# Six pairs of rounded slots, four more raw slots, and a rounding lead of five chunks in a hybrid decoder layer

## The edit

The pairs become six from `WO0 + 1` on, and `more_a`, four raw slots, takes their place from the point where the mixer's values are done. `LEAD` goes from 7 to 5, and the four early cuts in `first_steps` move accordingly.

```diff
@@ -121,13 +121,14 @@
 SQUARED = [sum(e[0] in ("xs", "ms") for e in RING[:r + 1]) for r in range(NRING)]
 RAW = 6
 HL = 4
-HL_ALL = 8
+HL_ALL = 6
 HL_MORE0 = WO0 + 1
-LEAD = 7
+LEAD = 5
 MORE_K, MORE_V = 4, 4
 MORE = MORE_K + MORE_V
 MORE_K0 = RPOS[("w", MEMK0 + 8)]
 MORE_V0 = RPOS[("w", WO0 + 8)]
+MORE_A = 4
 MORE_M = 4
 MORE_M0 = RPOS[("w", UP0 + 14)]
 
@@ -137,7 +138,7 @@
     slots, uses, before = [], [], []
     n = RAW
     for r in range(NRING):
-        n += {MORE_K0: MORE_K, MORE_V0: MORE_V, MORE_M0: MORE_M}.get(r, 0)
+        n += {MORE_K0: MORE_K, MORE_V0: MORE_V + MORE_A, MORE_M0: MORE_M}.get(r, 0)
         slots.append(next((s for s in range(n) if s not in slots), None))
         if slots[r] is None:
             slots[r] = slots[r - n]
@@ -302,10 +303,10 @@
             pe.append(("YN",))
             ew.append(("YN",))
         if m >= KT - 2:
-            cut_chunk(WO0 + (1, 3)[m - (KT - 2)])
+            cut_chunk(WO0 + (1, 2)[m - (KT - 2)])
     for i in range(MT):
         unit(("MV", 0, i))
-        cut_chunk(WO0 + (5, 6)[i])
+        cut_chunk(WO0 + (3, 4)[i])
     return pe, ew
 
 
@@ -394,6 +395,7 @@
             pt = sbt("pt", [P, 2, NT, 4 * TOK], F32R)
             pc_h, pc_l = sbt("pc_h", [P, NT, 16], F32R), sbt("pc_l", [P, NT, 16], F32R)
         w_h2, w_l2 = sb("w_h2", [P, HL_ALL - HL, CH], F32R), sb("w_l2", [P, HL_ALL - HL, CH], F32R)
+        more_a = sb("more_a", [P, MORE_A, CH])
         with in_turn() as sbt:
             sel = sbt("sel", [P, 528 + CPACK - 16], F32R)
             r_row = sbt("r_row", [P, SEQ + MEM])
@@ -438,7 +440,7 @@
             return vec[:, k:k + 1]
 
 
-        landed = [sem(f"landed{s}") for s in range(RAW + MORE + MORE_M)]
+        landed = [sem(f"landed{s}") for s in range(RAW + MORE + MORE_A + MORE_M)]
         half_landed = [sem(f"half_landed{n}") for n in range(len(HALVED))]
         rounded, split, used = sem("rounded"), sem("split"), sem("used")
         vec_landed, const_landed, own_landed, ownt_landed = (sem(n) for n in (
@@ -509,8 +511,10 @@
         def entry(r):
 
             s = SLOT[r]
-            return (raw[:, s, :] if s < RAW else more[:, s - RAW, :] if s < RAW + MORE else
-                    more_m[:, s - RAW - MORE, :])
+            for ring in (raw, more, more_a, more_m):
+                if s < ring.shape[1]:
+                    return ring[:, s, :]
+                s -= ring.shape[1]
 
         def entry_landed(eng, r):
             eng.wait_ge(landed[SLOT[r]], 16 * USE[r])
```

## The program it belongs to

```python
def reference(x, mem, ...):                      # x (1, 512, 1024), mem (1, 256, 1024), float32
    h = x
    h = h + hybrid_mixer(rmsnorm(h, g_mix), w_in, ...)            # 8 forgetting + 8 block-sparse heads, then y @ w_out
    h = h + memory_cross_attention(rmsnorm(h, g_cross), rmsnorm(mem, g_mem), w_q_mem, w_kv_mem, w_o_mem)
    h = h + conv_glu_ffn(rmsnorm(h, g_ffn), w_up, conv_w, conv_b, w_down)   # d_ff 2816
    return rmsnorm(h, g_final)

def memory_cross_attention(a, mem_n, w_q, w_kv, w_o):
    q = a @ w_q; k, v = split(mem_n @ w_kv)      # 4 heads of 256
    return (softmax(q k^T / 16) v) @ w_o

def conv_glu_ffn(a, w_up, conv_w, conv_b, w_down):
    g, u = split(a @ w_up)
    gc = conv_b + sum(conv_w[j] * shifted(g, j) for j in range(3))
    return (silu(gc) * u) @ w_down
```

## The kernel as it stood

| | |
|---|---|
| time, median of 3 runs | 335.51 us (335.13 to 335.8) |
| the profiled execution's time | 336.44 us |
| its span on the slowest core | 334.7 us |
| PE busy | 317.5 us (95%) |
| DVE busy | 238.4 us (71%) |
| ACT busy | 208.4 us (62%) |
| stream moved | 76.31 MB, mean 228 GB/s |
| `w_l` cuts, VectorE | 1220 to 1221 ns each |
| `w_h` rounding, ScalarE | 1050 to 1053 ns each |

### One profiled run, no edit

The page is one execution under the profiler, slowest core; times in us unless marked ns, Lnnn a source line. Parts: engine busy times, 40 slices in busy tenths (PEclk is TensorE's granted clock), DMA queues, the critical chain, the costliest instruction groups (busy, mean ns, idle before and its releaser), DMA issues.

```text
span 334.7 us, 5002 instructions; the slowest of 8 cores (330.5 to 334.7 us)
## 1 busy us (share of the span) xinstructions
PE 317.5 (95%) x1775; PEld 242.1 (72%) x1775; DVE 238.4 (71%) x452; ACT 208.4 (62%) x369; POOL 31.4 (9%) x69
## 2 busy tenths in 40 slices
PE   8699979999999999999999999999999999999880
PEld 6378369899888689999995776995456556765630
DVE  2535758664678756567669978866498899959884
ACT  3665365646663445445549593665799999867742
POOL 3005910010010202302100000000000000000000
PEclk9799997999999999999999999999999999999997
DMA  6999772441643382149696999999999999999911
GB/s 132 306 302 342 232 251 65 127 127 23 228 127 125 92 284 71 61 122 301 204 275 226 279 329 320 309 302 244 286 340 312 339 337 330 304 325 326 337 48 31
DMA packets 21653, 76.31 MB, mean 228 GB/s; under 512 B 2427, under 2 KB 2555, under 8 KB 21629
## 3 DMA queue, kind: packets, MB, share of 16 engines
q1 hardware_dynamic: 21549, 75.73, 71.8%
q0 software_dynamic: 80, 0.26, 0.4%
HBM read 75.72 MB, written 0.26 MB: 227 GB/s over the span
## 4 chain that ended last, share of the span: by engine, by line
PE 71%; DMA 14%; ACT 6%; DVE 5%; issue 2%; SPq 1%; ACTq 0%; DVEq 0%
PE bank L1504 18%; PE bank L1505 17%; PE bank L1506 17%; DMA more<-stream 12%; PE bank L1537 6%; ACT w_h L526 3%; DMA raw<-stream 3%; PE bank L1548 2%; DVE w_l L532 2%; PE bank L1803 2%; PE bank L1804 1%; PE bank L1611 1%; PE bank L1612 1%; PE bank L1872 1%; ACT g_c L1026 1%
## 5 line engine op out<-in xcount | busy, mean ns | idle before, releaser
L532 DVE TENSOR_TENSOR w_l<-raw,w_h 128x1024 fp32r<-128x1024 f32 x55 | 66.1, 1221 | 16.3 <-ACT w_h L526 15.8
L526 ACT ACTIVATE w_h<-raw 128x1024 fp32r<-128x1024 f32 x55 | 56.3, 1050 | 4.8 <-DMA raw<-stream 2.8
L532 DVE TENSOR_TENSOR w_l<-more,w_h 128x1024 fp32r<-128x1024 f32 x40 | 47.8, 1220 | 11.8 <-ACT w_h L526 11.8
L526 ACT ACTIVATE w_h<-more 128x1024 fp32r<-128x1024 f32 x40 | 41.1, 1053 | 5.7 <-DMA more<-stream 4.9
L1504 PE MATMUL bank<-w_h,x_l 128*128 128x256 f32 x128 | 37.8, 295 | 2.1 <-DVE w_l L532 2.1
L1505 PE MATMUL bank<-w_l,x_h 128*128 128x256 f32 x128 | 36.8, 288 | 0.0
L1506 PE MATMUL bank<-w_h,x_h 128*128 128x256 f32 x128 | 36.7, 287 | 0.0
L1504 PE MATMUL bank<-w_h,a_l 128*66 128x512 f32 x72 | 33.3, 463 | 0.2 <-DVE a_l L1316 0.2
L1505 PE MATMUL bank<-w_l,a_h 128*66 128x512 f32 x72 | 28.3, 393 | 0.0
L1506 PE MATMUL bank<-w_h,a_h 128*66 128x512 f32 x72 | 28.3, 393 | 0.0
L1504 PEld LDWEIGHTS bank<-w_h,x_l 128*128 128x128 f32 x128 | 25.0, 196 | 3.3 <-DVE w_l L532 2.3
(11 more groups left out here) (233 smaller groups left out, 714.4 us busy)
## 6 DMA issues: line engine op xcount, KB each, us to landing
raw<-stream SPq DMA_DIRECT2D x77, 512.0 KB, 8.6
more<-stream SPq DMA_DIRECT2D x50, 512.0 KB, 10.3
more_m<-stream SPq DMA_DIRECT2D x12, 512.0 KB, 12.8
raw<-stream SPq DMA_DIRECT2D x6, 256.0 KB, 6.9
cst<-consts SPq DMA_DIRECT2D x1, 364.5 KB, 10.2
h<-own SPq DMA_DIRECT2D x1, 264.0 KB
xot<-own_t SPq DMA_DIRECT2D x1, 264.0 KB, 9.8
k_s<-g_final POOLq DMA_DIRECT2D x1, 256.0 KB, 5.7
```

The costliest lines, as they stand in the source:

```text
L526: nc.scalar.activation(cut_slot(c)[0], entry(r), ACT.Copy).then_inc(rounded, 1)
L532: nc.vector.tensor_tensor(o_l, entry(r), o_h.bitcast(F32), ALU.subtract).then_inc(split, 1)
```

## Forecast, written ahead of the run

From 140 us on TensorE's own work was taken to bound the kernel. New waits of 12.5 us, less 2.3 us vanishing at the end, left about 10 us: 345.5 us predicted, range 340.0 to 348.5.

## Timing with the edit

Slower: a run takes 5.4% more time than it did.

The changed kernel took 354.31 us (median) against 335.65 us for the kernel before: a ratio of 1.0539, 95% interval 1.0503 to 1.0575. It is slower, as forecast, but by 18.7 us where about 10 were forecast, and outside the range. One of its six executions, at 384.0 us, was in a slow state, with the cores of one die at a lower clock; the ratio is that of the other five, whose median is 354.2 us. The profiled execution took 354.18 us, with a span of 352.4 us on its slowest core, core 3.

The account below looks back on a forecast made before the run.

Parts of the forecast that it names:

- The waits: Output projection to the gated blocks: TensorE waits for eight late cuts, WO0+7, MEMV1, WQ0, WQ0+1, WQ0+4, WQ0+7, MEMV2, UP0+3, and MEMV2+1.
- the chunk after the seventh: MEMV2+1, cut behind the minimum over scores like MEMV2: TensorE was to wait 0.4 us for it.
- Sum 12.5 us: Total of the new TensorE waits for cuts from the output projection on, taken as their whole cost: 12.5 us.
- The relief at the end: Down projection, 314 to 323 us: five waits for a remainder, 2.3 us together, vanish as the stream gets further ahead.
- 3 us of slack: Later blocks, after block 0: some 3 us of slack and no new wait.
- The other side: VectorE, freed of two early cuts, reaches the steps between sooner; waits vanish, 333.3 us; faster by over 0.2%: chance 0.04.

## Review

### Why the prediction had the direction right and the size wrong

**The main cause.** VectorE cuts the remainder of each weight chunk some chunks ahead of its use, at places fixed in its program. A lead of 5 chunks instead of 7 slides these cuts two places down, behind steps that wait for TensorE, some of them by way of ScalarE, and VectorE takes its work strictly in order. TensorE then waits for the cuts, and its clock is lowered after the waits. With the lead alone changed, the buffers left as they were, the kernel took 353.1 us against 333.7; with all buffers of the change and the cuts put back to nearly their old places it took 335.8. The Trainium skill, "PSUM — Partial Sum Buffer", section "Engine vs sequencer instructions", says that VectorE's queue is strictly first in, first out. The trace agrees: VectorE stood idle for 4.64 us with a cut of 1.21 us, whose chunk TensorE needed next, behind the minimum it was waiting to take.

**The waits: right, one by one.** The prediction followed each displaced cut along the rows of before and gave TensorE waits of 0.6, 2.1, 0.8, 1.2, 1.1, 2.0, 2.0 and 2.3 us, and 0.4 for the chunk after the seventh, 12.5 in all. Measured: 0.67, 2.06, 0.85, 0.88, 0.96, 2.08, 2.00 and 2.45, none for that last one, 12.0 in all. The method, reading which step a cut now stands behind and what that step waits for, needs no model: the old trace has every duration.

**The step that failed: "Sum 12.5 us" as the whole price of the waits.** It priced a wait as its idle time and put the clock at nothing. Four times on the slowest core the granted clock fell to half, 1.2 GHz, soon after a wait of 2.0 to 2.5 us, and no wait was longer. With throwaway matmuls put into the four longest waits the clock stayed at 1.00 through the stage, and the time fell from 353.5 to 348.7 us on one chip, with the order of the cuts unchanged: 4.8 us that the sum lacked. The Trainium skill, "TensorE: Matmul & The Clock Gate", Part 1, says that throttled is the default state of TensorE's clock and that activity releases it. The trace agrees in kind: 0.83, 0.85, 0.81 and 0.83 in four stretches of 10 us that hold or follow waits, 1.00 there before, and 1.00 again with the waits filled.

**A second term of that sum was small by 1.8 us.** The waits listed as 12.0 us lengthened their stage by 13.8 us at a full clock. The listed idle time starts at the modelled end of the matmul before, which lies behind the start of the next one: ahead of the wait of 2.06 us the matmuls start 0.23 us apart but are listed with 0.39, so that wait costs 0.16 us more than listed. Over eight waits that would be 1.3 of the 1.8 us; the rest was not followed up.

**The relief at the end: read from one core, and hardly there in the time.** The forecast took off 2.3 us of waits in the down projection. They are gone, and on the core that had them the stage was 2.3 us longer than after the change. But the seven other cores had only 0.3 to 1.3 us of such waits before, and the next slowest core was 0.8 us behind the slowest, so no more than that could come off the kernel's time in that execution. With the waits filled and the clock at 1.00 the kernel still took 14.5 us more than the kernel before beside it, although its stage grew by only 13.8: hardly any of the 2.3 us is seen in the time. Nor do the waits need the four slots to go: with the lead alone they are gone on the slowest core too, with 0.9 us left on another, and with the buffers and the cuts early 0.3 us is left.

**No slack was missed elsewhere.** The gated blocks were forecast to have 3 us of slack and no new wait; they take 55.2 us before and after on the slowest cores.

So the 18.7 us are, within the noise, 13.8 for the waits and 4.8 for the clock behind them, with hardly any relief to see, where the forecast had 12.5, nothing, and 2.3 off. The direction was not luck: the waits alone, found one by one ahead of the run, outweighed all that could be saved.

**The other side** that the prediction named, VectorE reaching the steps between sooner so that the waits vanish and 333.3 us are left (335.5 less 2.3 is 333.2), did not come about: those steps wait for TensorE's results, as the 4.64 us before the minimum show, so VectorE cannot reach them sooner.

**Still open:** with all buffers of the change and the cuts in nearly their old places the kernel took 2.2 us more than the kernel before; 0.7 of it is in the stage from the output projection to the gated blocks, about 1.4 was not located. A candidate, not shown, is the down projection: from its first chunk to its last it takes 22.5 us on every core with six pairs, and 21.7 on six of eight cores with eight pairs and the short lead.

### What to carry to other kernels

When work ahead is issued by place in an in-order engine's program, its lead is not a number of chunks but the list of steps that it stands in front of. Before shortening it, write down for each displaced piece the step that it now stands behind, and whether that step waits for the engine that needs the piece. And where TensorE was busy throughout and now starts to wait, price the clock as well as the idle time: here 12 us of listed waits cost 15 to 19 us of the stage, by core. A saving that the slowest core alone would have is worth no more than its distance to the next slowest.

### What was not expected of the hardware

The clock fell differently by core in one and the same execution. All eight cores of the changed kernel had 11.9 to 12.0 us of the same eight waits, but the granted clock from 184 to 230 us was 0.96 on cores 4 and 6, 0.93 on cores 0, 1 and 2, and 0.89 on cores 3, 5 and 7; the stage took 81.6 us on cores 4 and 6 and 85.7 to 85.9 us on cores 3, 5 and 7. What differs is how often the clock fell to half in the stage: once on cores 4 and 6, twice on core 0 (83.3 us), three times on cores 1 and 2 (84.3 us), four times on cores 3, 5 and 7. Above the 80.3 us at a full clock that is 1.3 to 1.5 us for each fall. Why the same wait lowered the clock on one core and not on another stays open. The metric is the slowest core's time, so it takes the unluckiest of eight.
